# Attention over a memory: three score tiles in a row, transposes amid the mixed values, copies in halves

### What is the reference?

```python
def mem_project(mem, w):
    n = mem.shape[0]
    return jnp.einsum('nmd,de->nme', mem, w).reshape(n, N_MEM, MEM_HEADS, MEM_HEAD_DIM)

def mem_attend(x, k, v, w_q, w_o):          # x: 1 x 512 x 1024, k and v: 1 x 256 x 4 x 256
    n, t, _ = x.shape
    q = jnp.einsum('ntd,de->nte', x, w_q).reshape(n, t, MEM_HEADS, MEM_HEAD_DIM)
    s = jnp.einsum('nthc,nmhc->nhtm', q, k).astype(jnp.float32) * (MEM_HEAD_DIM ** -0.5)
    p = jax.nn.softmax(s, axis=-1).astype(x.dtype)
    o = jnp.einsum('nhtm,nmhc->nthc', p, v).reshape(n, t, D_MODEL)
    return jnp.einsum('nte,ed->ntd', o, w_o)

# in each of the two layers, after the mixer:
hp = layer_norm(DN_ALPHA * hp + mem_attend(hp, kp, vp, w_q[l], w_o[l]), ln_g[l, 1], ln_b[l, 1])
hs = layer_norm(DN_ALPHA * hs + mem_attend(hs, cache_mem_k[l], cache_mem_v[l], w_q[l], w_o[l]), ...)
# hs: 8 sequences of 4 tokens, each with cached keys and values of its own
```

### What was edited?

The pairs of banks are dealt anew: scores 0 to 3 go to A_, B_, D_, A_, mixed values to B_, D_, A_, B_. TensorE makes the scores of tiles 0, 1 and 2, then transposes tile 0, then makes scores 3; the mixed values of a tile are two halves (heads 0 and 1, heads 2 and 3), and the transposes of the next tile stand between them. The copy to `probT` is two halves: VectorE copies the first (new event `pt_first`), ScalarE the second. VectorE normalises tile 0 before it takes the maxima of tile 1. ScalarE writes `xhi` of a tile, and VectorE `xlo`, one step later than before, and both do their copy of the first cached keys ahead of the last tile's split.

```diff
@@ -236,7 +236,7 @@
             at += n
 
     LAYERED = dict(q_mm=KC // 2, q_copied=KC, kt_tr=NB + 1, kt_a=NB + 1, kt_b=NB + 1, score_mm=LASTT, prob_max=TILES,
-                   prob_exp=TILES, prob_norm=TILES, prob_tr=TILES, pt_copied=LASTT, att_mm=LASTT - 1, att_hi=TILES,
+                   prob_exp=TILES, prob_norm=TILES, prob_tr=TILES, pt_copied=LASTT, pt_first=LASTT, att_mm=LASTT - 1, att_hi=TILES,
                    att_lo=LASTT, sscore_mm=NB, os_copied=1, os_tr=1,
                    lg_copied=1, lg_zeroed=1, 
                    scaled=TILES, moe_combined=TILES, out_mm=LASTT, o_mm=LASTT)
@@ -436,7 +436,8 @@
 
         SCORE_BANK, VALUE_BANK = 0, 1
         IDLE_BANK, HIDDEN_BANK = 3, 6
-        MIXED_PAIR = (D_, D_, A_, B_)
+        SCORE_PAIR = (A_, B_, D_, A_)
+        MIXED_PAIR = (B_, D_, A_, B_)
 
         def head_rows(hh):
 
@@ -1016,9 +1017,9 @@
                     if t == 0:
                         pe.wait_ge(sig(f"kt{l}_a"), past(f"kt{l}_a") + 1)
                         pe.wait_ge(sig(f"kt{l}_b"), past(f"kt{l}_b") + 1)
-                    if t >= 2:
-                        pe.wait_ge(sig(f"prob{l}_exp"), past(f"prob{l}_exp") + t - 1)
-                    pair = pair_flat(t % 2)
+                    if t == LASTT - 1:
+                        pe.wait_ge(sig(f"prob{l}_exp"), past(f"prob{l}_exp") + 1)
+                    pair = pair_flat(SCORE_PAIR[t])
                     for j in range(KC):
                         hh, c = j // 2, j % 2
                         mm = pe.matmul(pair[:, hh * NMEM:(hh + 1) * NMEM], qT[:, j, cols(t)], KT[0][:, j, :],
@@ -1034,26 +1035,34 @@
                         mm = pe.transpose(pair[:, k, 0:m], prob[0:m, k * P:(k + 1) * P], ident[0:m, 0:m])
                     mm.then_inc(sig(f"prob{l}_tr"), 1)
 
-                def mixed_values(t):
-                    pe.wait_ge(sig(f"pt{l}_copied"), past(f"pt{l}_copied") + t + 1)
-                    if t == 0:
-                        pe.wait_ge(sig(f"raw_landed{iv % RING}"), LANDED[iv])
-                    elif t == 1:
-                        pe.wait_ge(sig(f"att{l}_lo"), past(f"att{l}_lo") + 1)
+                def mixed_heads(t, half):
+                    if half == 0:
+                        pe.wait_ge(sig(f"pt{l}_first"), past(f"pt{l}_first") + t + 1)
+                        if t == 0:
+                            pe.wait_ge(sig(f"raw_landed{iv % RING}"), LANDED[iv])
+                        if t < LASTT - 1:
+                            pe.wait_ge(sig(f"prob{l}_exp"), past(f"prob{l}_exp") + t + 2)
+                        else:
+                            pe.wait_ge(sig(f"att{l}_lo"), past(f"att{l}_lo") + 1)
+                    else:
+                        pe.wait_ge(sig(f"pt{l}_copied"), past(f"pt{l}_copied") + t + 1)
                     pair = pair_chunks(MIXED_PAIR[t])
-                    for j in range(KC):
+                    for j in range(half * KC // 2, (half + 1) * KC // 2):
                         for m in range(MT):
                             mm = pe.matmul(pair[:, j, :], v_rows[:, m, j * P:(j + 1) * P], probT[:, 2 * (j // 2) + m, :],
                                            start=(m == 0), stop=(m == MT - 1))
-                    mm.then_inc(sig("plain_used" if t == LASTT - 1 else f"att{l}_mm"), 1)
-
-                scores(0)
-                scores(1)
+                    if half:
+                        mm.then_inc(sig("plain_used" if t == LASTT - 1 else f"att{l}_mm"), 1)
+
+                for t in range(LASTT - 1):
+                    scores(t)
+                prob_columns(0, P)
+                scores(LASTT - 1)
                 for t in range(LASTT):
-                    prob_columns(t, P)
-                    if t + 2 < LASTT:
-                        scores(t + 2)
-                    mixed_values(t)
+                    mixed_heads(t, 0)
+                    if t + 1 < LASTT:
+                        prob_columns(t + 1, P)
+                    mixed_heads(t, 1)
 
                 pe.wait_ge(sig(f"pt{l}_copied"), past(f"pt{l}_copied") + LASTT)
                 pe.wait_ge(sig(f"att{l}_lo"), past(f"att{l}_lo") + 2)
@@ -1632,20 +1641,26 @@
                     act.activation(prob[:, 0:NMEM], ps[:, SCORE_BANK, 0:NMEM], ACT.Exp, bias=smax[:, LASTT, 0:1], scale=QSCALE,
                                    accum_out=ssum[:, LASTT, 0:1]).then_inc(sig(f"prob{l}_exp"), 1)
 
-                exponents(0, P)
-                for t in range(LASTT):
-                    act.wait_ge(sig(f"prob{l}_tr"), past(f"prob{l}_tr") + t + 1)
-                    if t:
-                        act.wait_ge(sig(f"att{l}_mm"), past(f"att{l}_mm") + t)
-                    act.activation(probT, pair_chunks(C_), ACT.Copy).then_inc(sig(f"pt{l}_copied"), 1)
-                    if t + 1 < LASTT:
-                        exponents(t + 1, P)
+                def mixed_hi(t):
                     if t < LASTT - 1:
                         act.wait_ge(sig(f"att{l}_mm"), past(f"att{l}_mm") + t + 1)
                     else:
                         act.wait_ge(sig("plain_used"), PLAIN[("v", l)] + 1)
                     act.activation(xhi[:, :, cols(t)], pair_chunks(MIXED_PAIR[t]), ACT.Copy).then_inc(sig(f"att{l}_hi"), 1)
-                for b in range(NB):
+
+                exponents(0, P)
+                for t in range(LASTT):
+                    if t + 1 < LASTT:
+                        exponents(t + 1, P)
+                    act.wait_ge(sig(f"prob{l}_tr"), past(f"prob{l}_tr") + t + 1)
+                    if t:
+                        act.wait_ge(sig(f"att{l}_mm"), past(f"att{l}_mm") + t)
+                    act.activation(probT[:, KC // 2:KC, :], pair_chunks(C_)[:, KC // 2:KC, :], ACT.Copy).then_inc(sig(f"pt{l}_copied"), 1)
+                    if t:
+                        mixed_hi(t - 1)
+                key_copy(l, 1)
+                mixed_hi(LASTT - 1)
+                for b in range(1, NB):
                     key_copy(l, b + 1)
                 sample_exponents()
                 for q in range(4):
@@ -2049,7 +2064,7 @@
 
                 def maxima(t, m):
                     dve.wait_ge(sig(f"score{l}_mm"), past(f"score{l}_mm") + t + 1)
-                    link(dve.tensor_reduce(smax[0:m, t, :], pair_flat(t % 2)[0:m, :].rearrange("p (h n) -> p h n", h=HEADS), AX, ALU.max))
+                    link(dve.tensor_reduce(smax[0:m, t, :], pair_flat(SCORE_PAIR[t])[0:m, :].rearrange("p (h n) -> p h n", h=HEADS), AX, ALU.max))
                     dve.tensor_scalar(smax[0:m, t, :], smax[0:m, t, :], -QSCALE, None, ALU.mult).then_inc(sig(f"prob{l}_max"), 1)
 
                 def normal(t, m):
@@ -2060,20 +2075,33 @@
                         ins = dve.tensor_scalar(v, v, ssum[0:m, t, hh:hh + 1], None, ALU.mult)
                     ins.then_inc(sig(f"prob{l}_norm"), 1)
 
+                def first_heads(t):
+                    dve.wait_ge(sig(f"prob{l}_tr"), past(f"prob{l}_tr") + t + 1)
+                    dve.tensor_copy(probT[:, 0:KC // 2, :], pair_chunks(C_)[:, 0:KC // 2, :]).then_inc(sig(f"pt{l}_first"), 1)
+
+                def mixed_lo(t):
+                    dve.wait_ge(sig(f"att{l}_hi"), past(f"att{l}_hi") + t + 1)
+                    lo_of(xlo[:, :, cols(t)], pair_chunks(MIXED_PAIR[t]), xhi[:, :, cols(t)]).then_inc(sig(f"att{l}_lo"), 1)
+
                 maxima(0, P)
+                normal(0, P)
                 maxima(1, P)
-                normal(0, P)
+                maxima(2, P)
                 for t in range(LASTT):
-                    if t + 2 < LASTT:
-                        maxima(t + 2, P)
+                    first_heads(t)
                     if t + 1 < LASTT:
                         normal(t + 1, P)
-                    dve.wait_ge(sig(f"att{l}_hi"), past(f"att{l}_hi") + t + 1)
-                    lo_of(xlo[:, :, cols(t)], pair_chunks(MIXED_PAIR[t]), xhi[:, :, cols(t)]).then_inc(sig(f"att{l}_lo"), 1)
+                    if t == 0:
+                        maxima(LASTT - 1, P)
+                    else:
+                        mixed_lo(t - 1)
+                key_copy(l, 1)
+                mixed_lo(LASTT - 1)
                 dve.wait_ge(sig(f"score{l}_mm"), past(f"score{l}_mm") + LASTT)
                 dve.wait_ge(sig(f"q{l}_only"), past(f"q{l}_only") + 1)
                 for b in range(NB):
-                    key_copy(l, b + 1)
+                    if b:
+                        key_copy(l, b + 1)
                     if b == NB // 2:
                         link(dve.memset(p_only, 0.0))
                 dve.wait_ge(sig(f"sscore{l}_mm"), past(f"sscore{l}_mm") + NB)
```

### Where does the old version spend its time?

The page is one execution under the profiler, slowest core; times in us unless marked ns, Lnnn a source line. Parts: engine busy times, 40 slices in busy tenths (PEclk is TensorE's granted clock), DMA queues, the critical chain, the costliest instruction groups (busy, mean ns, idle before and its releaser), DMA issues.

```text
span 1567.8 us, 22176 instructions
## 1 busy us (share of the span) xinstructions
PE 1451.5 (93%) x8615; PEld 1189.4 (76%) x8615; DVE 1087.3 (69%) x1329; ACT 707.6 (45%) x649; POOL 217.9 (14%) x328
## 2 busy tenths in 40 slices
PE   7899999899789999998999988998897999999985
PEld 5788789767578888885489956798676788888862
DVE  2625670456689999993979995703556799999945
ACT  3532131332367777772132123314304677777730
POOL 1101120002211111111400012200012121111113
PEclk9999999999999999999999999999999999999998
DMA  9520074153579999996773001651616699999964
GB/s 337 209 113 1 32 254 185 65 225 136 189 263 396 380 375 383 382 352 245 240 213 108 29 1 43 203 182 76 268 61 251 225 387 381 376 365 374 374 252 172
DMA packets 107140, 356.76 MB, mean 228 GB/s; under 512 B 12538, under 2 KB 42266, under 8 KB 90146
## 3 DMA queue, kind: packets, MB, share of 16 engines
q1 hardware_dynamic: 87952, 312.89, 53.8%
q0 software_dynamic: 15840, 40.03, 6.8%
q10 hardware_dynamic: 3265, 2.68, 0.6%
HBM read 343.33 MB, written 28.72 MB: 237 GB/s over the span
## 4 chain that ended last, share of the span: by engine, by line
PE 75%; DVE 14%; issue 4%; ACT 3%; DMA 2%; POOL 2%; SPq 0%; POOLq 0%; DVEq 0%; ACTq 0%
PE ps L1195 33%; PE ps L728 15%; PE ps L759 9%; PE ps L1338 4%; DVE wlo L1865 2%; PE ps L1181 2%; PE ps L1024 2%; PE ps L1046 2%; DVE arena L2417 2%; PE ps L999 2%; DVE gb L2417 2%; DVE xlo L1868 1%; PE ps L712 1%; DVE bn L1878 1%; DVE wlo L2101 1%
## 5 line engine op out<-in xcount | busy, mean ns | idle before, releaser
L2101 DVE TENSOR_TENSOR wlo<-raw,whi 128x2048 fp32r<-128x2048 f32 x128 | 289.9, 2285 | 25.4 <-ACT whi L1662 25.3
L1195 PE MATMUL ps<-whi,xhi 128*128 128x512 f32 x768 | 289.9, 405 | 13.9 <-issue 5.8
L1195 PE MATMUL ps<-wlo,xhi 128*128 128x512 f32 x768 | 283.2, 396 | 0.0
L1195 PE MATMUL ps<-whi,xlo 128*128 128x512 f32 x768 | 282.6, 395 | 0.0
L1662 ACT ACTIVATE whi<-raw 128x2048 fp32r<-128x2048 f32 x128 | 243.2, 1919 | 33.1 <-PE ps L1195 29.4
L1195 PEld LDWEIGHTS ps<-whi,xhi 128*128 128x128 f32 x768 | 143.1, 190 | 45.6 <-issue 8.7
L1195 PEld LDWEIGHTS ps<-wlo,xhi 128*128 128x128 f32 x768 | 145.1, 189 | 34.1
L1195 PEld LDWEIGHTS ps<-whi,xlo 128*128 128x128 f32 x768 | 145.9, 190 | 32.8
L2101 DVE TENSOR_TENSOR wlo<-arena,whi 128x2048 fp32r<-128x2048 f32 x64 | 146.3, 2287 | 19.0 <-ACT whi L1662 19.0
L1865 DVE TENSOR_TENSOR wlo<-raw,whi 128x2048 fp32r<-128x2048 f32 x48 | 108.7, 2286 | 64.0 <-ACT whi L1477 64.0
L1868 DVE TENSOR_TENSOR xlo<-ps,xhi 128x1024 fp32r<-128x1024 f32 (+2 forms) x108 | 107.1, 995 | 54.2 <-ACT xhi L1647 20.6
(11 more groups left out here) (346 smaller groups left out, 2148.1 us busy)
## 6 DMA issues: line engine op xcount, KB each, us to landing
raw<-in_w_up_dram SPq DMA_DIRECT2D x66, 1024.0 KB, 8.6
arena<-in_w_gate_dram SPq DMA_DIRECT2D x60, 1024.0 KB, 8.5
raw<-in_w_down_dram SPq DMA_DIRECT2D x60, 1024.0 KB, 7.8
raw<-in_w_k_dram SPq DMA_DIRECT2D x8, 1024.0 KB, 8.2
raw<-in_w_v_dram SPq DMA_DIRECT2D x8, 1024.0 KB, 11.4
raw<-in_w_q_dram SPq DMA_DIRECT2D x8, 1024.0 KB, 9.1
whi_rows<-in_cache_mem_k_dram SPq DMA_DIRECT2D x8, 1024.0 KB, 4.9
raw<-in_w_o_dram SPq DMA_DIRECT2D x8, 1024.0 KB, 6.8
```

Source lines behind the costliest of these rows:

```text
L1195: mm = pe.matmul(ps[:, bank + half, :], x[:, k, :], w[s][:, at:at + 512], start=(k == 0 and n == 0), stop=(k == 2 * k_unit - 1 and n == 2))
L2101: dve.tensor_tensor(wlo[s % RING][:, :], moe_raw[moe_slot(l, k)], whi[s % RING][:, :].bitcast(F32), ALU.subtract).then_inc(sig("lo_made"), 1)
```

### How fast was the old version?

| | before |
|---|---|
| median of 3 runs | 1577.04 us (1575.01 to 1578.44) |
| profiled execution, its own time | 1570.88 us |
| profiled execution, span of the trace | 1567.8 us |
| TensorE matmul busy | 1451.5 us (93%) |
| VectorE busy | 1087.3 us (69%) |
| ScalarE busy | 707.6 us (45%) |
| GpSimd busy | 217.9 us (14%) |
| mean granted TensorE clock | 0.982 |
| chain that ended last, by engine | TensorE 75%, VectorE 14%, issue 4%, ScalarE 3%, DMA 2%, GpSimd 2% |
| chain, lines of the prompt's attention | L1024 (scores) 2%, L1046 (mixed values) 2% |
| key transposes, L999 | 2% of the chain |

### What did the forecast say?

Attention over the memory rows was taken as bound by TensorE, its waits and low clock: 2.8 + 1.9 + 2.3 + 0.4 - 0.6 = 6.8 us a layer, 13.6 us for two, giving 1563.5 us, range 1558 to 1569.

### What happened to the run time?

New time over old: 0.9895, so faster.

The changed kernel took 1560.12 us (median of 4, 1559.97 to 1563.83) against 1577.74 us before; the ratio is 0.9895 with a 95% interval of 0.9880 to 0.9909.

What follows compares the result with a forecast made beforehand.

Steps and rivals of the forecast that it cites:

- the first wait: Prompt attention, each layer: TensorE waits 2.8 us for VectorE's normalisation before turning tile 0's shares; predicted to go.
- the low clock behind it: Transposes and 16 score matmuls after that 2.8 us gap run at granted clock 0.74; 1.9 us a layer to regain.
- the waits for the copy of the turned shares: Tiles 2 and 3: mixed values wait for ScalarE's copy, no scores left to cover it; 2.3 us a layer saved.
- one wait at the keys: Key transposes behind the mixed values wait for a key copy; 0.4 us a layer saved.
- waits that would come back: Tiles 1 and 2: exponents end 0.2 to 0.3 us after TensorE is ready; about 0.6 us a layer lost.
- What passes through: Behind the attention stage: loads move forward with their releasing matmuls, so nearly all of 13.6 us passes through.
- The rival: Attention: tighter ScalarE-VectorE exchange opens a 2.8 us gap plus 1.9 us low clock per tile, about 1600 us; slower: 0.02.
- the first gap: The 2.8 us TensorE wait before tile 0's transposes; the third score tile, 3.5 us, was to fill it.

### Why was the prediction right, and what it did not see?

**The main cause.** The kernel became faster because TensorE no longer stands still, or runs behind a wait at half clock, in the prompt's attention. The stage went from 43.91 to 37.20 us in both layers, 13.4 us together, of a measured gain of 17.6 us by the medians (ratio 0.9895, interval 0.9880 to 0.9909) and of 13.5 us when the same kernel was timed again (1563.07 against 1576.57 us, ratio 0.9911).

**The sum.** The prediction added, for one layer, the first wait, the low clock behind it, the waits for the copy of the turned shares and one wait at the keys, and took off waits that would come back. Counted between the starts of TensorE's groups in the two traces (a wait from where the group before could have been followed at its usual pace, which for the first two score tiles is 7.01 us behind their start, as where unread matmuls follow them at once):

| us per layer | predicted | measured |
|---|---|---|
| wait for tile 0's shares | 2.8 | 2.94 |
| low clock behind it | 1.9 | 1.74 |
| waits for the copy, tiles 2 and 3 | 2.3 | 2.65 |
| key transposes | 0.4 | 0.44 |
| new waits for exponents, tiles 1 and 2 | -0.6 | -1.12 |
| mixed values, slower right behind a wait | none | 0.06 |
| sum | 6.8 (by its terms) | 6.71 |

The terms of the gain are within 0.35 us. The wait that comes back was taken as half of what it is: the profile shows 0.39 us of idle at each of the two places, 0.56 us from start to start, because the exponents wait for the whole transposes and end 1.94 us after they start, beside 1.78 us for half a tile of mixed values. The other waits also measured larger start to start than their rows say, and so the sum came out all the same: that the misses cancel to 0.1 us is luck, while the waits that go and come are the ones that were named.

**The low clock.** The prediction took the granted clock of 0.74 behind the 2.8 us wait as an effect of that wait. It argued this from one place; the runs show it. With 12 matmuls whose result nobody reads in the wait, and nothing else changed, the clock stayed at 1.00, and the transposes and 16 score matmuls behind took 4.39 us in place of 6.07. The Trainium skill (TensorE: Matmul & The Clock Gate, section "Why this matters for your kernels") advises against long idle gaps between bursts of matmuls, because the clock falls back after them. The direction agrees with these traces. The length that it gives for such a gap does not part the cases here: waits of 2.77 and 2.78 us lowered the clock, and one of 3.07 us, in the kernel with three score tiles in a row alone, did not. The measurement decides.

**What passes through.** The prediction said that the loads behind the stage move forward with the matmuls that release them. They do: from the first score matmul of the cached keys to the transposes of the samples' shares it is 21.87 us before and after (311.53 to 333.40, 306.28 to 328.15), and in the second layer 21.86 us (1100.50 to 1122.36, 1091.21 to 1113.07).

**The rival.** A gap like the first for each of four tiles would have given about 1600 us. In the full change no wait of that size came. But the mechanism is real: with only the three score tiles in a row, the new banks and VectorE's new order, and the mixed values and the copy left whole, TensorE waited 3.07 us ahead of mixed values 1 and again ahead of mixed values 2, the clock fell behind three of these four waits of the two layers, and the kernel took 1582.3 us against 1576.57, 5.7 us slower. The banks of mixed values 1 and 2 still hold scores there, and the exponents that read them come behind a whole copy on ScalarE (1.02 us of copy, 1.84 us of exponents). In the full change ScalarE makes these exponents ahead of its half of the copy, and half a tile of mixed values runs meanwhile on TensorE: the same two waits are 0.39 us. Which of the two does more was not tried.

**Which part gives how much.** The prediction let the third score tile fill the first gap and named VectorE's new order (tile 0 normalised ahead of tile 1's maxima) as something that helps it. That holds for the full change, and the tile does not even need the new order. What the prediction did not see is that the new order alone, without a third tile, takes most of the cost of that gap:

| kernel | stage us (layers 0, 1) | time, us | kernel before beside it |
|---|---|---|---|
| before | 43.91, 43.91 | | |
| before, tile 0 normalised ahead of tile 1's maxima | 40.87, 40.88 | 1571.2 | 1577.62 |
| before, first wait filled with unread matmuls | 42.22, 42.23 | 1574.88 | 1576.57 |
| three score tiles, new banks and VectorE's new order, no more | 46.05, 47.69 | 1582.3 | 1576.57 |
| full change, scores and banks as before | 37.72, 37.80 | 1561.25 | 1576.57 |
| full change, VectorE's order as before | 37.20, 37.20 | 1562.71 | 1577.62 |
| full change | 37.20, 37.20 | 1563.07 | 1576.57 |

The swap of two VectorE steps alone makes 3.0 of the 6.7 us per layer: it shortens the first wait to 1.42 us, and behind that the clock stayed full. Halves, transposes amid the mixed values and early key copies together make 3.1 us more. The three score tiles in a row with their new deal of banks are worth the last 0.5 to 0.6 us: they take away the 1.42 us but bring the two waits for the exponents, which the old deal does not have. The times can't tell this last step (1561.25 and 1563.07 us beside the same runs of before, ratios 0.9900 and 0.9911 with intervals that overlap); the traces can. With the third score tile in place the swap is worth nothing (37.20 us either way). So what a part is worth depends on what is there already: the swap and the third tile are two covers for one wait, each enough to keep the clock up behind it.

**What stays open.** The first measurement's gain was 3 to 4 us more than the two stages give. The second timing and the full change with VectorE's old order (ratio 0.9917, the same stage) gave 13.5 and 14.9 us; the full change with scores and banks as before gave 15.3 us where its two stages give 12.3. The executions of one kernel differ in low-clock stretches far from the attention: the profile of the kernel after has 0.66 from 10 to 20 us, where the one before has 1.00 at the same work. The surplus is of the size of such differences; that they are its cause was not tried. How the halves, the transposes amid the values and the key copies share their 3.1 us was not taken apart either, and no run has them without either cover for the first wait.

### What carries over to other kernels?

Ahead of a change of the whole pipeline, look at the order of the engine on which the first tile waits: here one swap on VectorE, the step that releases TensorE ahead of the one that doesn't, gave nearly half of the gain in the stage (3.0 of 6.7 us). When tiles of scores are pulled forward, follow each bank to its last reader: a bank that is dealt to the next product while the exponents still read it moves the wait, and needs work between the two and the exponents early (here half a tile of mixed values lies between, and ScalarE makes the exponents ahead of its copy). Count a wait of TensorE with what the clock costs behind it, and two covers for the same wait only once.

### What did the runs show of the hardware?

- Behind waits of TensorE of 2.78 and 2.77 us the granted clock was 0.72 over the next 6.07 and 6.06 us, in both layers; waits of 1.42 us did not lower it, in four stages (both layers of two kernels, 4.39 us for the same transposes and scores behind each). Of four waits of 3.07 us three did: mixed values of 3.64 us became 5.27 to 5.28 us.

The window behind the first 3.07 us wait, and the window behind the second, in the kernel with three score tiles in a row alone:

```profile
291.07:294.71 3.64, 3.64 (x32) 3.64 (x33) 1.21 (x5) 0.00 (x0) 0.00 (x0) 1.00 0.02 5
298.82:304.10 5.28, 5.28 (x33) 5.28 (x34) 1.21 (x5) 0.00 (x0) 0.00 (x0) 0.68 0.00 0
```

The same 32 matmuls, the same wait ahead, two clocks. So the length of a wait alone does not say whether the clock falls.
- 12 matmuls of 128x128 in float32, 2.84 us of work without a reader, were enough to hold the clock at 1.00 where a wait of 2.8 us had lowered it, in both layers.
- A wait cost more from start to start than its row of idle says: 1.32 us against 1.16 for the mixed values 2, 0.56 against 0.39 for the second tile in the kernel after.
